# One more raw place for a query unit, a later turn of the second mixer's queries, and other orders on ScalarE and VectorE

## The edit

A raw place at 155 (in the home of the compression tokens' high copies, `cx_hi` of kind 1) is added for unit q0 alone, loaded once all low parts of the tokens x are made; so q1, q2, q3 and cmp_w1_1 each take the place of an earlier unit than before, while cmp_w1_2, cmp_w1_3, kw and ks wait for the same units as they did. `blocks_high(1)`, which writes that home, now waits for TensorE to be through with q0 and comes after the split of q3. The turn of the second mixer's queries moves from ahead of hidden piece 2 to ahead of piece 7, and the ScalarE and VectorE work on them from ahead of the splits of cmp_w1_2 to behind them, ahead of those of cmp_w1_3. VectorE's and ScalarE's orders between the tokens and the query projections are rewritten, GpSimd's copy of the core's own tokens waits for q1 in place of q2, and the order model holds `o_low` of the first two steps back by 3 us.

```diff
--- before.py
+++ after.py
@@ -103,7 +103,8 @@
 LAST = len(UNITS) - 1
 QUERIES_AT = 194
 WINDOW_KEYS_AT, TURNS_AT = 147, 77
-RAW_RING = ([(3 + 8 * i, 0, LAST) for i in range(5)] + [(67, INPUT_READ + 6, LAST), (WINDOW_KEYS_AT, U["out0"], LAST)]
+TOKENS_AT = 155
+RAW_RING = ([(3 + 8 * i, 0, LAST) for i in range(5)] + [(TOKENS_AT, U["q0"], U["q0"])] + [(67, INPUT_READ + 6, LAST), (WINDOW_KEYS_AT, U["out0"], LAST)]
             + [(107, U["out1"], LAST), (115, U["out2"], LAST), (QUERIES_AT, U["out3"], LAST)]
             + [(TURNS_AT + 16 * i, U["up3"], LAST) for i in range(2)] + [(177, U["up3"], LAST)])
 HI_RING = ([(43 + 8 * i, 0, LAST, 0) for i in range(3)] + [(186 + 8 * i, 0, U["q3"], 0) for i in range(2)]
@@ -203,7 +204,7 @@
                "dve": ("out", "o_low", "gelu_cube", "gelu_end", "cmp_low", "kw_low", "low", "sums", "maxima", "ks_low",
                        "split_low"), "pool": ("scale",)}
     eager = {"split_high": -0.3, "split_low": -0.3, "piece": -0.1, "branch_b": -0.1, "branch_a": -0.1,
-             "project_kw": -0.2, "project_ks": -0.2}
+             "project_kw": -0.2, "project_ks": -0.2, ("o_low", 0): -3.0, ("o_low", 1): -3.0}
     engine_of = {kind: engine for engine, kinds in engines.items() for kind in kinds}
 
     def handover(producer, engine):
@@ -273,7 +274,7 @@
                 need = needs(kind, n) if n < len(work[kind]) else None
                 if need is not None and all(len(ends[k]) >= count for k, count in need.items()):
                     start = max([free[engine]] + [ends[k][count - 1] + handover(k, engine) for k, count in need.items() if count > 0])
-                    ready.append((start - eager.get(kind, 0.0), rank, engine, kind, n, start))
+                    ready.append((start - eager.get((kind, n), eager.get(kind, 0.0)), rank, engine, kind, n, start))
         _, _, engine, kind, n, start = min(ready)
         free[engine] = start + work[kind][n]
         ends[kind].append(free[engine])
@@ -618,6 +619,8 @@
             if RAW_BEFORE[n] is not None:
 
                 sp.wait_ge(unit_done, RAW_BEFORE[n] + 1)
+            elif RAW_RING[RAW_SLOT[n]][0] == TOKENS_AT:
+                sp.wait_ge(xl_ready, len(X_PARTS))
             elif RAW_RING[RAW_SLOT[n]][0] == WINDOW_KEYS_AT:
                 sp.wait_ge(scores_done, len(PARTS))
             elif RAW_RING[RAW_SLOT[n]][0] == QUERIES_AT:
@@ -695,8 +698,7 @@
 
 
         pool.wait_ge(xl_ready, len(X_PARTS))
-        pool.wait_ge(unit_done, U["q2"] + 1)
-        pool.wait_ge(q_turned, 2)
+        pool.wait_ge(unit_done, U["q1"] + 1)
         pool.tensor_copy(xoh[:, :, :], xh[:, :, OWN:SEQ]).then_inc(own_copied, 1)
         pool.tensor_copy(xol[:, :, :], xl[:, :, OWN:SEQ]).then_inc(own_copied, 1)
 
@@ -780,13 +782,14 @@
                 split(U["kv0"] + k // 2)
             act.wait_ge(x_loaded[part], 16)
             act.activation(xh[:, k, cols], x_raw[:, k, cols], ACT.Copy).then_inc(xh_ready, 1)
-        for name in ("kb", "v0", "v1", "q0"):
+        for name in ("kb", "v0", "v1"):
             split(U[name])
         act.wait_ge(unit_done, U["kb"] + 1)
         keys_high("swa", KB_BANK)
+        values_high(0)
+        split(U["q0"])
+        blocks_high(0)
         split(U["q1"])
-        values_high(0)
-        blocks_high(0)
         values_high(1)
         split(U["q2"])
         act.wait_ge(v_done, GATED_GROUP + 1)
@@ -794,7 +797,6 @@
         values_high(GATED_GROUP)
         act.wait_ge(vt_done, 1)
         act.activation(vt_rows[:, :], ps[:, VT_BANK, 0:TURNED_TOKENS], ACT.Copy).then_inc(vt_copied, 1)
-        blocks_high(1)
         for group in range(GATED_GROUP + 1, len(VALUES)):
             values_high(group)
 
@@ -803,13 +805,13 @@
             act.activation(q_rows[side][:, :], ps[:, Q_BANK[side], :], ACT.Copy).then_inc(q_copied[side], 1)
 
         split(U["q3"])
+        act.wait_ge(unit_done, U["q0"] + 1)
+        blocks_high(1)
         query_rows(0)
         split(U["cmp_w1_0"])
         queries_high("swa")
-        split_half(U["cmp_w1_1"], 0)
+        split(U["cmp_w1_1"])
         query_rows(1)
-        split_half(U["cmp_w1_1"], 1)
-        queries_high("nsa")
 
 
         def hidden_out():
@@ -911,6 +913,8 @@
                 compressed_high()
             else:
                 split_half(*BESIDE[n])
+                if n == 1:
+                    queries_high("nsa")
         act.wait_ge(exp_warm, 1)
         act.activation(warm[:, :], eps[:, :], ACT.Sqrt).then_inc(sqrt_warm, 1)
         for name in ("out2", "out3"):
@@ -1037,25 +1041,25 @@
                 split(U["kv0"] + k // 2)
             dve.wait_ge(xh_ready, part + 1)
             dve.tensor_tensor(xl[:, k, cols], x_raw[:, k, cols], xh[:, k, cols], ALU.subtract).then_inc(xl_ready, 1)
-        for name in ("kb", "v0", "v1", "q0"):
+        for name in ("kb", "v0", "v1"):
             split(U[name])
         dve.wait_ge(unit_done, U["kb"])
         blocks(0)
-        keys_low("swa", KB_BANK, (0, 1))
-        split(U["q1"])
         values_low(0)
+        split(U["q0"])
         blocks(1, (0, 1))
         values_low(1)
-        split(U["q2"])
+        split(U["q1"])
         blocks(1, (2, 3))
         values_low(GATED_GROUP)
+        split(U["q2"])
         blocks_low(0)
-        keys_low("swa", KB_BANK, (2, 3))
+        keys_low("swa", KB_BANK)
         for group in range(GATED_GROUP + 1, len(VALUES)):
-            if group == len(VALUES) - 1:
-                blocks_low(1)
             values_low(group)
 
+        split(U["q3"])
+        blocks_low(1)
         dve.wait_ge(sinks_in, 16)
         dve.tensor_scalar(sink_neg[:, :], sink_row[:, :], -1.0, None, ALU.mult).then_inc(sink_neg_ready, 1)
         dve.wait_ge(query_in, 16)
@@ -1069,11 +1073,9 @@
         cmp_gates = gate[:, :].rearrange("p (h b) -> p h b", b=BRANCHES)[:, :, 0]
         dve.tensor_scalar(cmp_gates, cmp_gates, seen[:, :], None, ALU.mult).then_inc(gate_fixed, 1)
 
-        split(U["q3"])
         split(U["cmp_w1_0"])
         queries_low("swa")
         split(U["cmp_w1_1"])
-        queries_low("nsa")
 
         def gelu_cube():
             dve.wait_ge(hidden_copied, 1)
@@ -1176,6 +1178,8 @@
                 compressed_low()
             else:
                 split_half(*BESIDE[n])
+                if n == 1:
+                    queries_low("nsa")
 
         halves = [slice(half * HALF, (half + 1) * HALF) for half in range(2)]
 
@@ -1528,7 +1532,7 @@
             if piece == 0:
                 pe.wait_ge(v_lo_ready, GATED_GROUP + 1)
                 pe.wait_ge(gate_ready, 1)
-            elif piece == 2:
+            elif piece == 7:
                 pe.wait_ge(vt_copied, 1)
                 turn_queries("nsa")
             pe.wait_ge(cx_lo_ready, kind + 1)
```

## The program it belongs to

```python
def compress_blocks(blocks, pos, w1, w2):
    h = jax.nn.gelu(jnp.einsum('bclgd,ldf->bcgf', blocks + pos[:, None, :], w1))
    return jnp.einsum('bcgf,fd->bcgd', h, w2)

def hybrid_mixer(u, ...):
    q_a, kc, vc, ks, vs, kw, vw, g_a, q_b, k_b, v_b, gate_a, gate_b = jnp.split(u @ w_in, ...)
    o_a = nsa_attention(q_a, kc, vc, ks, vs, kw, vw, g_a, ..., w1k, w2k, ..., w1v, w2v)  # top-k 16 of 16 blocks
    o_b = banded_attention(q_b, k_b, v_b, ..., SWA_WINDOW, sinks)                         # window 128
    merged = sigmoid(gate_a) * (o_a @ w_branch_a) + sigmoid(gate_b) * (o_b @ w_branch_b)
    return merged @ w_out

def reference(x, ...):
    h = layer_norm(alpha * x + hybrid_mixer(x, ...), ln1_g, ln1_b)
    ff = square(relu(h @ w_up)) @ w_down          # 1024 -> 4096 -> 1024
    return layer_norm(alpha * h + ff, ln2_g, ln2_b)
```

## Where the time went without the edit

| what | before |
|---|---|
| median of 3 timed runs | 300.86 us (299.58 to 301.44) |
| the profiled execution's own time | 301.69 us |
| span of its slowest core (core 2) | 299.9 us (all cores 296.5 to 299.9) |
| TensorE busy | 284.0 us, 95% |
| VectorE busy | 253.5 us, 85% |
| ScalarE busy | 216.2 us, 72% |
| DMA, hardware queue | 70.36 MB, 71.4% of 16 engines' span |
| chain that ended last | TensorE 82%, VectorE 11%, ScalarE 2%, DMA 2%, issue 2% |
| mean granted TensorE clock of core 2 | 0.991 |

### Profiler output for the unedited kernel

One profiled execution on the slowest core, in us unless ns is written; L12 is line 12 of the kernel. 1 busy time (PEld: TensorE's weight loads), 2 busy tenths in 40 slices (PEclk: granted clock), 3 DMA queues, 4 the chain that ended last, 5 costly groups with the idle time before them and its releaser, 6 DMA issues.

```text
span 299.9 us, 4165 instructions; the slowest of 8 cores (296.5 to 299.9 us)
## 1 busy us (share of the span) xinstructions
PE 284.0 (95%) x1469; PEld 235.6 (79%) x1469; DVE 253.5 (85%) x386; ACT 216.2 (72%) x331; POOL 46.0 (15%) x55
## 2 busy tenths in 40 slices
PE   5999999998799999999999999989999999999990
PEld 1688999988798887688887876757888888888880
DVE  2676699978986889999996999888899879779595
ACT  3764774479678598989799997517998879878630
POOL 1002008004011410892354000000000000000000
PEclk9799999999999999999999999999999999999998
DMA  6999760499774068404746999999999999999101
GB/s 147 329 323 271 252 197 0 153 314 302 228 267 140 0 251 310 143 0 142 264 155 210 272 318 349 335 337 331 352 332 324 299 345 333 339 335 374 76 2 70
DMA packets 15237, 71.37 MB, mean 238 GB/s; under 512 B 1456, under 2 KB 1728, under 8 KB 8816
## 3 DMA queue, kind: packets, MB, share of 16 engines
q1 hardware_dynamic: 14912, 70.36, 71.4%
q0 software_dynamic: 304, 0.74, 0.9%
HBM read 70.57 MB, written 0.52 MB: 237 GB/s over the span
## 4 chain that ended last, share of the span: by engine, by line
PE 82%; DVE 11%; ACT 2%; DMA 2%; issue 2%; POOL 1%; DVEq 0%; SPq 0%; ACTq 0%
PE ps L1308 57%; PE ps L1356 8%; PE ps L1512 3%; PE ps L1499 3%; PE ps L1484 2%; PE ps L1639 2%; DVE w_lo L986 2%; DMA x_raw<-x_t 2%; DVE pt_lo L1135 2%; DVE p_wc L1119 2%; PE ps L1696 1%; PE ps L1718 1%; DVE k_slc L994 1%; PE ps L1475 1%; ACT k_slc L749 1%
## 5 line engine op out<-in xcount | busy, mean ns | idle before, releaser
L986 DVE TENSOR_TENSOR w_lo<-w_raw,w_hi 128x1024 fp32r<-128x1024 f32 (+3 forms) x126 | 138.3, 1149 | 10.4 <-ACT w_hi L742 10.0
L742 ACT ACTIVATE w_hi<-w_raw 128x1024 fp32r<-128x1024 f32 (+3 forms) x126 | 117.3, 984 | 16.5 <-DMA w_raw<-w_q 5.3
L1308 PE MATMUL ps<-w_hi,turned_hi 128*128 128x512 f32 (+1 forms) x68 | 26.5, 390 | 0.0
L1308 PE MATMUL ps<-w_hi,u_hi 128*128 128x512 f32 (+1 forms) x68 | 25.8, 379 | 0.0
L1308 PE MATMUL ps<-w_hi,turned_lo 128*128 128x512 f32 (+1 forms) x68 | 25.7, 378 | 0.0
L1308 PE MATMUL ps<-w_lo,turned_hi 128*128 128x512 f32 (+1 forms) x68 | 25.7, 377 | 0.0
L1308 PE MATMUL ps<-w_hi,u_lo 128*128 128x512 f32 (+1 forms) x68 | 25.6, 377 | 0.0
L1308 PE MATMUL ps<-w_lo,u_hi 128*128 128x512 f32 (+1 forms) x68 | 25.6, 377 | 0.0
L1135 DVE TENSOR_TENSOR pt_lo<-ps,pt_hi 128x512 fp32r<-128x512 f32 (+1 forms) x32 | 21.2, 684 | 2.8 <-ACT pt_hi L850 2.6
L850 ACT ACTIVATE pt_hi<-ps 128x512 fp32r<-128x512 f32 (+1 forms) x32 | 18.1, 595 | 1.9 <-PE ps L1499 1.7
L1308 PE MATMUL ps<-w_hi,xh 128*128 128x256 f32 (+3 forms) x56 | 18.6, 333 | 0.0
(11 more groups left out here) (205 smaller groups left out, 649.7 us busy)
## 6 DMA issues: line engine op xcount, KB each, us to landing
w_raw<-w_up SPq DMA_DIRECT2D x16, 1024.0 KB, 20.8
w_raw<-w_down SPq DMA_DIRECT2D x16, 1024.0 KB, 22.7
w_raw<-w_gate SPq DMA_DIRECT2D x8, 1024.0 KB, 7.1
w_raw<-w_q SPq DMA_DIRECT2D x4, 1024.0 KB, 6.6
w_raw<-w_cmp_w SPq DMA_DIRECT2D x4, 1024.0 KB, 8.8
w_raw<-w_branch SPq DMA_DIRECT2D x4, 1024.0 KB, 5.6
w_raw<-w_out SPq DMA_DIRECT2D x4, 1024.0 KB, 14.4
x_raw<-x_t SPq DMA_DIRECT2D x5, 512.0 KB, 10.9
```

Of the source, the lines that this page charges most:

```text
L742: act.activation(hi_of(n)[:, tiles], unit(w_raw, RAW_SLOT, n)[:, tiles], ACT.Copy).then_inc(w_hi_ready, 1)
L986: dve.tensor_tensor(lo_of(n)[:, tiles], unit(w_raw, RAW_SLOT, n)[:, tiles], hi_of(n)[:, tiles], ALU.subtract).then_inc(w_lo_ready, 1)
L1308: done = pe.matmul(to, stat, moving[columns], start=first and n == 0, stop=last and n == 2)
```

## On the chip

The edit cost 3.1% of the run time.

The changed kernel takes 310.47 us (median), the kernel before 300.81 us in the same comparison: ratio 1.0308, 95% interval 1.0252 to 1.0365. The forecast was 299.9 us and a range up to 301.6 us. By the ratio the change costs 3.1%, some 9.3 us; the spans, averaged over the cores and runs, are 307.1 us, against 297.8 us for the kernel before in the comparison of the experiments.

What follows compares the result with a forecast made beforehand. TensorE bounds the kernel where the change acts. Waits of 1.1 and 1.6 us removed, one of 2.1 us added, give 0.6 us; 0.4 for o_low and steadier loads makes 1.0 us gained: 299.9 us, range 297.6 to 301.6.

Steps and rivals of the forecast that it cites:

- some tenths of a us either way: Holding back o_low of the first two steps: tenths of a us; 0.4 us gain added for it and steadier loads.
- No new wait from the early place for unit q0, nor from VectorE's new order: Early q0 lets q3 load while the DMA queue is silent; no new wait, as TensorE's queue there is long.
- cmp_w1_1 and the rewritten query splits come late as well: Strongest way to slower: first mixer's query work and delayed blocks_high(1) crowd ScalarE; some 2 us more stall, 302.2 us.
- finds its rows long ready: 1.1 us go: Second mixer's query turn, moved to hidden piece 7: TensorE's 1.1 us wait for query rows ahead of piece 2 goes.
- no longer stand behind the queries: 1.6 us go: Splits of cmp_w1_2 now come before the second mixer's query work: TensorE's 1.6 us wait for its low half goes.
- The same chain now stands ahead of cmp_w1_3: Query chain of 6.4 us against 4.3 us of TensorE work: a new 2.1 us wait ahead of hidden piece 12.
- 0.6 us gained: Sum for the moved query turn: waits of 1.1 and 1.6 us removed, one of 2.1 us added.
- can hardly bring more than about 3 us: Limit on the gain: TensorE idles 2.71 us between 60 and 78 us, and little in the rest of the attention.

## Review

### Why the prediction was wrong

The main cause: the entry in the order model that holds back `o_low` of the first two steps by 3 us (`o_low` is VectorE's small subtraction that makes the low part of an attention output, `o_lo_swa` or `o_lo_nsa`). The prediction put it at "some tenths of a us either way". It costs the whole loss, some 9 to 11 us by these two runs. Taken out of the changed kernel, the time falls from 310.5 to 300.6 us (ratio to the kernel before 1.0004, 0.9977 to 1.0030); put alone into the kernel before, it gives 311.1 us (1.0357, 1.0326 to 1.0389).

How it costs that, step by step:

- **The hold is a priority, not a delay of 3 us.** The model picks, again and again, what can start first, holds added. For a part that has long been ready, "start" is the present moment, so 3 us are added anew at every pick, and a steady supply of weight splits and probabilities wins each time. The first two `o_low` go from places 47 and 53 of VectorE's 132 entries (counted from 0) to places 128 and 129, the two of the second mixer (nsa), which must follow them, to the end. On the chip o_lo_swa moves from 116 us to 179 us.
- **TensorE waits for it.** All that is left for TensorE then is the branch products, and the first needs o_lo_swa. It stands still 7.5 us on every core. In the kernel before, two branch products even ran ahead of the last value products.
- **An engine's list is a queue.** VectorE idled 2.19 us for the last output part while o_lo_swa, whose inputs had been there for some 50 us, stood behind it in the list. The Trainium skill, page "PSUM — Partial Sum Buffer", section "Engine vs sequencer instructions", says that the queues of ScalarE, VectorE and GpSimd are strict FIFO. The trace agrees: o_lo_swa did not start in those 2.19 us.
- **Behind the wait TensorE runs at half clock.** The products start 0.43 us apart for about 5 us, which is 512 columns at 1.2 GHz, where 0.23 us is usual, at the level of 2.4 GHz. With 30 matmuls that compute nothing put into the wait, the granted clock stayed at 1.00 and the products started 0.23 us apart. The kernel took 308.8 us; its span, averaged over the cores, was 305.3 us in place of 307.1 us, 1.9 us less. The Trainium skill, page "TensorE: Matmul & The Clock Gate", section "What's actually happening", has the same two levels, and says that activity releases the throttle; the filled wait agrees.
- **In sum,** by the ratios to the kernel before: with the first two `o_low` moved up by hand in VectorE's list, all else kept, 5.0 us came back (304.5 us); with all four moved up, 3.3 us more (301.2 us). The last 0.8 us, to 300.6 us without the hold, is too small for these intervals, but averaged over the cores the spans differ by 1.3 us: the hold shuffled other entries too, and with them all eight cores wait 0.6 to 1.7 us for low parts of probabilities.

The other steps of the prediction:

- **No new wait from the early place for unit q0, nor from VectorE's new order.** Right for most cores, and no loss in sum. (The place also brings cmp_w1_0 forward: it takes the place of v0, before that of v1, which the description of the change leaves out.) Two of eight cores in the changed kernel's profile waited 1.4 and 2.0 us for the turned value rows, as ScalarE stood behind a query unit's load in its list (3.2 us on the slowest core). In the profiles of the five variants with the same early place only one core had this wait, of 0.6 us. Whether the place or chance of the DMA timing makes it was not tried.
- **"cmp_w1_1 and the rewritten query splits come late as well", the prediction's way to a slower kernel, "a stall of some 2 us more".** It came, but smaller: four of eight cores of the changed kernel waited 0.4 to 1.0 us ahead of hidden piece 4, the first of that unit (the hidden pieces are quarters of the compression MLP's first-layer units), and with the hold taken out one core did, 0.6 us. The kernel before has no such wait. Its share of the time was not measured apart. The longest in the changed kernel, on core 2:

```profile
68.96 0.36 PE L1312 MATMUL ps<-w_hi,cx_hi 128*128 128x256 f32 x1 [0.95 <-DVE w_lo L990]
```

- **The turn of the second mixer's queries, moved from ahead of hidden piece 2 to ahead of piece 7, "finds its rows long ready: 1.1 us go"; the splits of cmp_w1_2 "no longer stand behind the queries: 1.6 us go".** Both waits went. But the reason for the first was wrong: with the turn back ahead of piece 2 the rows still cause no wait. What removed it is among the early place and the rewritten orders, which were not tried apart.
- **"The same chain now stands ahead of cmp_w1_3": the queries' turn, scaling and low parts, then the unit's low half, a wait of 2.1 us.** Right in kind and nearly in size: 1.7 to 1.8 us on every core.
- **The sum, "0.6 us gained".** The sum compared with the wrong alternative. Without the hold the change is even with the kernel before (1.0004); with the turn also put back it takes 298.5 us (0.9944, 0.9917 to 0.9971). So the early place and the new orders bring some 1.7 us, and the later turn gives 1.8 us back on the slowest core, 1.0 us averaged over the cores: a wait of 1.7 to 1.8 us in place of 0.9 to 1.1 us, and on two of eight cores half clock behind it, 3.4 us long on the slowest core.

The bound that the change "can hardly bring more than about 3 us" was a bound on gains, and it held. The failed step was the size of the held-back `o_low`: tenths of a us were written down for it, in one term of 0.4 us of gain with the steadier loads, and the lists that it gives were not worked out. They follow from the program alone, and the places 128 to 131, behind the last weight splits and right where TensorE has nothing else left, would have shown a wait of microseconds.

### What to carry to other kernels

A weight in a greedy list scheduler (a program that orders the work by taking, again and again, what can start first) is not worth its number: write out the lists for both versions and look where the touched entry went, and who waits for it last. A small operation that is ready early and needed late can be put off, but not behind work that has no such need; give it a latest place, not a handicap that is counted anew at each pick. When one change bundles several, take out each: here the early place and the new orders gained 0.6%, the later turn lost as much again, and both were hidden behind a loss of 3%.

### What the runs showed that had not been expected

- A wait of only 1.75 us was followed by half clock on one core: 256-column matmuls started 0.21 us apart from 79.2 to 82.6 us, against 0.12 us before and after. With the same wait most other cores kept the full clock, and with 0.9 to 1.1 us all eight did. The kernel before has a case too: on core 4, behind its wait of 1.9 us for the query rows, such matmuls start 0.21 us apart. And on the slowest core of the changed kernel, behind the wait of 2.0 us for the turned value rows, the granted clock is 0.61 from 52 to 56 us. So a wait of some 2 us or less can cost more than its own length, on some cores and not on others; what decides it the runs do not show.
- A wait that the profile puts down to "issue" had a releaser after all. With other matmuls ahead of it the rest of the same wait was named `DVE o_lo_swa`.
